# All cached key and value pages fetched by SP, with one load of four page numbers a unit

### Which function is being tuned?

```python
k_past = cache_k[l][page_table].reshape(bs, n_pages * PAGE_SIZE, AT_HEADS, AT_DH)
v_past = cache_v[l][page_table].reshape(bs, n_pages * PAGE_SIZE, AT_HEADS, AT_DH)
xs, ss, ksn, vsn = hybrid_layer(xs, c_sample, PAST_LEN, state_hgrn[l], k_past, v_past, lb_all[l], *w)
# in hybrid_layer
k_all = jnp.concatenate([k_past.astype(k.dtype), k], axis=1)
v_all = jnp.concatenate([v_past.astype(v.dtype), v], axis=1)
o_b = moba_attend(q, k_all, v_all, pos).reshape(B, T, AT_WIDTH)
# in moba_attend: scores of the own block and of the 3 best past blocks, one softmax, then
o = jnp.einsum('bhqkl,bhqkld->bhqd', p_sel, v_sel) + jnp.einsum('bhql,bqlhd->bhqd', p_own, v_own)
```

### Which lines change?

SP fetches all four pages of every unit. A unit's four page numbers are read by one load with four values (for values with a stride of one row of the table), and this load stands ahead of the wait for the slot. ScalarE and GpSimd fetch no cached pages any more, and TensorE waits on one semaphore a value unit.

```diff
-    def load_values(queue, u, j, which, landed, group):
-
-        for q in which:
-            pg = queue.value_load(pgt[0:1, bass.ds(u + (q * NPG + 3 * NPG * group), 1)], min_val=0, max_val=pools["cache_v"].shape[1] - 1)
-            queue.dma_start(ring[:, KV_SLOT[j], q * 512:(q + 1) * 512], pools["cache_v"][0, bass.ds(pg, 1), :, :].rearrange("o p n -> p (o n)"))\
-                .then_inc(sem(f"{landed}{j}"), 16)
-
-    def load_pages(queue, pool, b, j, which, landed):
-
-        for q in which:
-            pg = queue.value_load(pgt[0:1, bass.ds(b * NPG + (4 * j + q), 1)], min_val=0, max_val=pools[pool].shape[1] - 1)
+    def page_numbers(first, step):
+
+        at = pgt[0:1, bass.ds(first, 4)] if step == 1 else pgt[0:1, bass.ds(first, 3 * step + 1)][:, ::step]
+        return nc.values_load_multi_w_load_instructions(at, engines=[mybir.EngineType.SP], min_val=0, max_val=pools["cache_k"].shape[1] - 1)[1]
+
+    def load_pages(queue, pool, pages, j, landed):
+
+        for q, pg in enumerate(pages):
             queue.dma_start(ring[:, KV_SLOT[j], q * 512:(q + 1) * 512], pools[pool][0, bass.ds(pg, 1), :, :].rearrange("o p n -> p (o n)"))\
                 .then_inc(sem(f"{landed}{j}"), 16)
...
             for j in range(4):
+                pages = page_numbers(4 * j, 1)
                 sp.wait_ge(sem("lo_split"), 2 * (NW - NSLOT + j + 1))
-                load_pages(sp, "cache_k", 0, j, range(3), "k_landed")
+                load_pages(sp, "cache_k", pages, j, "k_landed")
             with sp.Fori(1, NSEQ) as b:
                 for j in range(4):
+                    pages = page_numbers(b * NPG + 4 * j, 1)
                     sp.wait_ge(sem("key_slots"), b * 4 + (j - 3))
-                    load_pages(sp, "cache_k", b, j, range(3), "k_landed")
+                    load_pages(sp, "cache_k", pages, j, "k_landed")
...
                     for j in range(4):
+                        pages = page_numbers(r * 4 + (j + 3 * NPG * group), NPG)
                         sp.wait_ge(sem("value_slots"), r * 4 + (j - 3))
-                        load_values(sp, r * 4 + j, j, range(2), "v_landed", group)
+                        load_pages(sp, "cache_v", pages, j, "v_landed")
...
-            for j in range(4):
-                pool.wait_ge(sem("key_slots"), 4 * NSEQ - 3 + j)
-                load_values(pool, j, j, [3], "v3_landed", 0)
-            for group in range(2):
-                with pool.Fori(4 * group + (group == 0), 4 * group + 4) as r:
-                    for j in range(4):
-                        pool.wait_ge(sem("value_slots"), r * 4 + (j - 3))
-                        load_values(pool, r * 4 + j, j, [3], "v3_landed", group)
...
-                    load_pages(act, "cache_k", b, j, [3], "k_landed")
...
-                    load_values(act, 4 * b + j, j, [2], "v_landed", b // 4)
...
-                pe.wait_ge(sem(f"v_landed{j}"), 48 * (b + 1))
-                pe.wait_ge(sem(f"v3_landed{j}"), 16 * (b + 1))
+                pe.wait_ge(sem(f"v_landed{j}"), 64 * (b + 1))
```

More of the change, by code:

```diff
@@ L297, in _ @@
             for j in range(4):
+                pages = page_numbers(4 * j, 1)
                 sp.wait_ge(sem("lo_split"), 2 * (NW - NSLOT + j + 1))
-                load_pages(sp, "cache_k", 0, j, range(3), "k_landed")
+                load_pages(sp, "cache_k", pages, j, "k_landed")
             with sp.Fori(1, NSEQ) as b:
                 for j in range(4):
+                    pages = page_numbers(b * NPG + 4 * j, 1)
                     sp.wait_ge(sem("key_slots"), b * 4 + (j - 3))
-                    load_pages(sp, "cache_k", b, j, range(3), "k_landed")
+                    load_pages(sp, "cache_k", pages, j, "k_landed")
             for j in range(4):
+                pages = page_numbers(j, NPG)
                 sp.wait_ge(sem("key_slots"), 4 * NSEQ - 3 + j)
-                load_values(sp, j, j, range(2), "v_landed", 0)
+                load_pages(sp, "cache_v", pages, j, "v_landed")
             sp.wait_ge(sem("kt_used"), 4 * NSEQ)
@@ L539, in _ @@
             hi_a(19)
[L541 to L547, removed]
-                    load_pages(act, "cache_k", b, j, [3], "k_landed")
             hi_a(20)
-            act.wait_ge(sem("table_landed"), 16)
-            keys(0, 0)
             evac_in(9, 19)
@@ L558, in _ @@
             act.activation(vtok[0:TSA, 2, :], ps[0:TSA, 6, :], ACT.Copy).then_inc(sem("v_tok"), 1)
-            keys(0, 1)
             act.activation(proj[:, HF:HF + 4, :], proj[:, HF:HF + 4, :], ACT.Sigmoid).then_inc(sem("sig_f"), 1)
-            keys(0, 2)
             evac_in(10, 21)
-            keys(0, 3)
             act.wait_ge(sem("k_turned_tok"), 1)
@@ L576, in _ @@
             act.activation(hkt[:, :, :], proj[:, HF:HF + 4, :], ACT.Ln).then_inc(sem("logf"), 1)
-            keys(1, 0, 1)
             act.wait_ge(sem("b_ready"), 1)
             act.activation(hqt[:, :, :], hb[:, :, :], ACT.Exp).then_inc(sem("eb"), 1)
-            keys(1, 2)
             act.wait_ge(sem("kd_ready"), 1)
@@ L592, in level_exp @@
                 act.activation(hx[li % 2][:, :, 0:r], hx[li % 2][:, :, 0:r], ACT.Exp).then_inc(sem("lv_exp"), 1)
-            keys(1, 3)
             level_exp(0)
-            keys(2, 0)
             scores(0)
             level_exp(1)
-            keys(2, 1, 2, 3)
             act.wait_ge(sem("h_turned"), 1)
@@ L605, in _ @@
             act.activation(hvs[:, :, :], ps[0:TSA, 7, :].rearrange("p (h d) -> p h d", h=HH), ACT.Copy).then_inc(sem("h_tok"), 1)
-            keys(3, 0)
             scores(1)
@@ L610, in _ @@
                 if b > 2:
-                    keys(b + 1, 0)
                     scores(b - 1)
@@ L614, in _ @@
                         level_exp(2 * b - 3)
-                keys(b + 1, 1, 2)
                 if 2 * b - 2 < 7:
                     level_exp(2 * b - 2)
-                keys(b + 1, 3)
             scores(6)
[L621 to L627, removed]
-                    load_values(act, 4 * b + j, j, [2], "v_landed", b // 4)
-            value_pages(0, 0)
             act.wait_ge(sem("d_done"), 1)
             act.activation(D0[:, :, :], ps[:, 2, :].rearrange("p (h d) -> p h d", h=HH), ACT.Copy).then_inc(sem("d0_ready"), 1)
-            value_pages(0, 1, 2, 3)
             scores(7)
@@ L640, in _ @@
                 act.activation(S[:, b, :], S[:, b, :], ACT.Exp, bias=stat[:, 304 + b:305 + b], accum_out=stat[:, 320 + b:321 + b]).then_inc(sem("s_exp"), 1)
-            value_pages(1, 0, 1, 2, 3)
-            value_pages(2, 0, 1, 2)
             act.wait_ge(sem("o_done"), 1)
@@ L648, in _ @@
             act.activation(hx[0][:, :, :], hb[:, :, :], ACT.Square).then_inc(sem("o_sq"), 1)
-            value_pages(2, 3)
-            value_pages(3, 0)
             act.wait_ge(sem("o_sum"), 1)
@@ L654, in _ @@
             act.activation(hx[1][:, :, SAMP], ps[:, 6, 0:HH * TSA].rearrange("p (h d) -> p h d", h=HH), ACT.Sqrt, scale=1.0 / DK, bias=C("eps")).then_inc(sem("o_root"), 1)
-            value_pages(3, 1, 2)
             act.wait_ge(sem("state_p"), 1)
@@ L666, in _ @@
             for h in range(AH + 1):
[L667 to L670, removed]
                 if h == 5:
```

### What does the profiler show before the change?

How to read it: one execution, slowest core, us unless ns; L and a number is a source line. 1 busy time by engine, 2 the same in 40 slices (tenths; PEclk the granted TensorE clock), 3 DMA queues, 4 the chain that set the end, 5 groups by cost and what they waited for, 6 DMA issues and landing times.

```text
span 799.5 us, 13906 instructions
## 1 busy us (share of the span) xinstructions
PE 713.2 (89%) x5179; PEld 624.9 (78%) x5179; DVE 411.5 (51%) x494; ACT 263.7 (33%) x374; POOL 87.5 (11%) x127
## 2 busy tenths in 40 slices
PE   4669999999898999994997878995599999999995
PEld 1268998999888999993542337994599999999994
DVE  0553224237396777767237735657644535453426
ACT  1244234344461111003021223344354645432422
POOL 2040000010130256100111110000300000000000
PEclk9879999999999999997657998998799999999997
DMA  9866886882577678786859899651155465544301
GB/s 324 302 259 227 317 299 231 317 297 93 177 212 229 206 235 233 236 269 175 314 173 347 281 375 357 220 178 35 52 158 166 151 188 158 177 132 160 130 1 60
DMA packets 94260, 168.88 MB, mean 211 GB/s; under 512 B 6449, under 2 KB 37865, under 8 KB 91010
## 3 DMA queue, kind: packets, MB, share of 16 engines
q1 hardware_dynamic: 76562, 137.68, 50.8%
q10 hardware_dynamic: 14368, 19.86, 8.2%
q0 software_dynamic: 3280, 10.64, 3.5%
HBM read 163.44 MB, written 4.72 MB: 210 GB/s over the span
## 4 chain that ended last, share of the span: by engine, by line
PE 79%; DVE 9%; DMA 6%; SPq 2%; ACT 2%; issue 1%; POOL 0%; ACTq 0%; DVEq 0%
PE ps L1236 17%; PE ps L1237 17%; PE ps L1238 17%; PE ps L1363 14%; DMA ring<-cache_v 3%; PE ps L1247 3%; PE ps L1377 3%; PE ps L1408 2%; DMA ring<-w_in 2%; DMA ring<-w_ada 1%; DVE KT L927 1%; SPq L262 1%; PE ps L1439 1%; PE ps L1291 1%; PE ps L1568 1%
## 5 line engine op out<-in xcount | busy, mean ns | idle before, releaser
L1236 PE MATMUL ps<-h_hi,w_hi 128*128 128x288 f32 x704 | 211.9, 301 | 18.8 <-POOL h_lo L378 18.8
L806 DVE TENSOR_TENSOR w_lo<-ring,w_hi 128x1024 fp32r<-128x1024 f32 (+1 forms) x128 | 152.8, 1222 | 147.4 <-ACT w_hi L485 147.3
L1237 PE MATMUL ps<-h_lo,w_hi 128*128 128x288 f32 x704 | 209.4, 297 | 0.0
L1238 PE MATMUL ps<-h_hi,w_lo 128*128 128x288 f32 x704 | 208.5, 296 | 0.0
L485 ACT ACTIVATE w_hi<-ring 128x1024 fp32r<-128x1024 f32 (+1 forms) x128 | 129.9, 1042 | 163.7 <-PE ps L1238 85.5
L1236 PEld LDWEIGHTS ps<-h_hi,w_hi 128*128 128x128 f32 x704 | 133.6, 190 | 26.4 <-issue 14.1
L1238 PEld LDWEIGHTS ps<-h_hi,w_lo 128*128 128x128 f32 x704 | 134.2, 191 | 0.0
L1237 PEld LDWEIGHTS ps<-h_lo,w_hi 128*128 128x128 f32 x704 | 133.9, 190 | 0.1
L1363 PE MATMUL ps<-KT,Wq 128*128 128x128 f32 x1024 | 121.2, 280 | 7.4 <-DVE KT L927 7.4
L1363 PEld LDWEIGHTS ps<-KT,Wq 128*128 128x128 f32 x1024 | 118.9, 196 | 8.6 <-issue 4.1
L927 DVE STREAM_TRANSPOSE KT<-ring 128x2048 f32<-128x2048 f32 x32 | 73.9, 2308 | 36.6 <-PE ps L1363 36.2
(11 more groups left out here) (282 smaller groups left out, 818.0 us busy)
## 6 DMA issues: line engine op xcount, KB each, us to landing
ring<-w_ada SPq DMA_DIRECT2D x24, 1024.0 KB, 6.6
ring<-cache_k SPq DMA_DIRECT2D x96, 256.0 KB, 3.5
ring<-w_in SPq DMA_DIRECT2D x22, 1024.0 KB, 10.1
ring<-w_gu SPq DMA_DIRECT2D x44, 512.0 KB, 4.7
ring<-cache_v SPq DMA_DIRECT2D x64, 256.0 KB, 5.4
ring<-w_down SPq DMA_DIRECT2D x10, 1024.0 KB, 5.0
ring<-cache_k ACTq DMA_DIRECT2D x32, 256.0 KB, 3.5
ring<-cache_v POOLq DMA_DIRECT2D x32, 256.0 KB, 5.8
```

The lines of the kernel that those rows point to most:

```text
L806: dve.tensor_tensor(w_lo[:, par, k, :], slot4(s)[:, k, :], w_hi[:, par, k, :].bitcast(F32), ALU.subtract).then_inc(sem("lo_split"), 1)
L1236: pe.matmul(dst, h, x_hi, start=first, stop=False)
L1237: pe.matmul(dst, h, x_lo, start=False, stop=False)
L1238: return pe.matmul(dst, l, x_hi, start=False, stop=last)
```

### How fast was the old version?

| what | value |
|---|---|
| median of 3 runs | 799.46 us (792.03 to 802.95) |
| profiled execution, its own time | 801.46 us |
| its span | 799.5 us |
| TensorE matmul busy in the span | 713.2 us (89%) |
| VectorE, ScalarE, GpSimd busy | 411.5, 263.7, 87.5 us |
| moved by the DMA engines | 168.88 MB, mean 211 GB/s |
| key stage, roughly | 236 to 364 us |
| softmax of the cached scores, roughly | 364 to 378 us |
| value stage, roughly | 378 to 484 us |

### Did it help?

Run time went up by 3.0%.

The changed kernel takes 823.39 us (median of 4 runs, 820.88 to 825.16) against 801.05 us (median of 4 runs) for the kernel before beside it: ratio 1.0299, 95% interval 1.0215 to 1.0384. It is slower by some 3%, about 22 us; the forecast was 795 us.

The account below looks back on a forecast made before the run. The prediction took bandwidth to bound the value stage, 2.8 us a unit against SP's 2.6 us. Page order and a freed ScalarE were to return 4 us of 10 to 16 us idle: 795 us, range 785 to 804.

Parts of the forecast that it names:

- the key stage does not move: Key stage: TensorE has no gap (40.00 of 40 us busy), so transfer issue order is off the path; SP does not become the limit.
- the price of the load: Value stage, on SP: one load 0.71 us plus four issues of 0.47 us make 2.6 us a unit.
- that bandwidth is the limit: Value stage: its end runs at 379 GB/s, 2.8 us a unit of 1.05 MB, and bandwidth stays the limit after the change.
- where SP waits for the slot the load is hidden: Value stage, on SP: the load, 0.71 of 2.6 us a unit, is hidden where SP waits for the slot.
- the way to the other side: Value stage: a single queue fails to saturate transfers; 0.8 us more on 28 units, 22 us, 821 us; slower by over 2% 0.04.
- one queue can be enough: Value stage: SP alone fetches a unit in 2.6 us, under the 2.8 us of the bandwidth.
- the order of the pages: Value stage: pages landing strictly unit by unit help return a guessed 4 us of TensorE's 10 to 16 us idle time.

### Why was the prediction wrong?

**The main cause.** SP became the limit of the value stage by its serial work: the load, the checks and the issues, one after another on its sequencer. The forecast priced that work at 2.6 us a unit of four pages, under the 2.8 us that it took for the bandwidth; it measured 4.18 us. On three queues the kernel before had fetched a unit about every 3.4 us, SP alone fetched one about every 4.2 us, so the transfers of the stage fell from 297 to 245 GB/s and the stage grew from 105.7 to 128.9 us: 23.2 us, or 0.83 us on each of the 28 units that follow the first four. It is shown by removal: with the range checks of the page numbers left out, and nothing else changed, SP's unit fell to 3.13 us and the kernel took 799.79 us instead of 823.39.

**Right: the key stage does not move.** The forecast said that TensorE has no gap there and that SP does not become the limit. The stage's matmuls end at 363.9 in both kernels. SP still waited 35.3 us on VectorE's transposes there, against 37.1 before. The forecast's reason, that four pages would cost SP less than the 3.5 us of three, was not right: with a load of four neighbours, as the key stage has it, a unit cost 3.60 us where it was measured, in the value stage of the kernel with a second copy of the page table.

**Wrong: the price of the load.** The forecast took one load of four numbers to cost what a load of one had cost, 0.71 us up to the issue, and came to 0.71 + 4 x 0.47 = 2.6 us a unit, just under the 2.8 us of the bandwidth. But those 0.71 us were 0.26 us of load, about 0.25 us of checking that one number against the size of the pool, and 0.2 us of address work. Only the load instruction is shared by four numbers; the check comes once for each, 1.07 us a unit in the changed trace, and with the checks left out the unit was 1.05 us shorter. Issues cost 0.51 us each, not 0.47, which adds 0.15 us. Load, checks, the way to the first issue and four issues make 0.87 + 1.07 + 0.21 + 2.03 = 4.18 us.

**Put at nothing: the layout of the numbers.** The page numbers of a value unit lie 16 apart in the table, and the strided load of four took 0.87 us; the load of four neighbours, in the key stage, took 0.30. With a second copy of the table in unit order the load took 0.30 us in the value stage too, the unit 3.60 us, and the kernel 810.53 us. The Trainium skill gives a floor of about 600 ns for a `tensor_load` (DMA: Bandwidth & Descriptors, Latency and other measured facts). This case's trace does not agree: 0.26 to 0.30 us for one number or four neighbours, 0.87 for four with a stride.

**Wrong: that bandwidth is the limit.** The forecast took the 379 GB/s of the last 24 us, 2.8 us for a unit of 1.05 MB, as the limit of the whole stage, and measured SP's work against it. Over the whole stage the kernel before moved 297 GB/s. In one stretch of it TensorE had no gap while the transfers moved 177 GB/s (kernel before: us, busy time of PE, PEld, DVE, ACT, POOL, then PEclk, DMA share, GB/s):

```profile
400.00:420.00 20.00, 20.00 (x76) 8.64 (x72) 7.09 (x10) 5.22 (x8) 2.15 (x4) 0.61 0.57 177
```

Without range checks and with the numbers side by side, SP waited 29.1 us for slots that TensorE frees, and transfers were 5% of the chain between 377 and 472 us. So TensorE shares in setting the pace, and the loss is 0.83 us a unit, not 4.18 - 2.8 = 1.4. In the last 24 us, too, the chain of the kernel before ran through SP's loads and issues from 460.41 to 469.99 before it came to the transfer of 7.71 us; the forecast drew its limit from that transfer and the 379 GB/s alone.

**Wrong: "where SP waits for the slot the load is hidden".** It is, but a queue that limits a stage does not wait. SP's waits for value slots fell from 36.6 us to 7.2, one wait, so the load stood ahead of the wait and still cost its full time on the path.

**Right in kind, too lightly weighed: the way to the other side.** The forecast named 0.8 us more a unit and 821 us as its strongest way to be slower, and gave slower by over 2% a chance of 0.04. A 2.6 us sum that runs 0.2 us under the limit, with a load instruction that no row showed, deserved a far wider range. That 821 came so close to 823.39 is luck in part: no row stood behind the 0.8, SP's unit came out 1.6 us above its sum, and the stage lost only 0.83 us a unit, since it had run at about 3.4 us a unit before.

**Right: one queue can be enough.** With no range checks and the numbers side by side, SP's unit was 2.57 us, near the 2.6 us that the forecast had summed up for the kernel with its checks, SP waited for slots again, and the kernel took 796.98 us: a little faster than before (ratio 0.9958, interval 0.9931 to 0.9985). So one queue is no handicap by itself; it moved 308 GB/s in the value stage, where the three queues of the kernel before had moved 297. The Trainium skill says that the queues of SP and of ScalarE each own a ring on each of the same 16 DMA engines and are no DMA engines of their own (DMA: Bandwidth & Descriptors, Queues, rings and completion order); the 308 GB/s of the one queue agree. How much of the small gain comes from the order of the pages, and how much from a ScalarE without register work, was not separated.

**Moving the pages alone would have been worse.** With all pages on SP but one load for each page behind the wait, a unit took 4.79 us and the kernel 845.59 us (one run). The shared load won back part of what the move cost.

### What carries over to other kernels?

Add up a queue's serial work for one unit (load, check of each number, wait, each issue) and compare it with the time in which the stage takes up a unit (here about 3.4 us before the change, not the 2.8 us of the bandwidth at its best): a second and third queue are worth keeping as long as one queue's sum is larger. Price a multi-value load by its parts, since checks come once for each value, and keep the values that are loaded together side by side. A load ahead of a wait is free only while there is a wait.

### What did the runs show that was not expected?

- A register load of four neighbouring numbers takes 0.30 us, hardly more than of one (0.26 to 0.28 us), while four numbers 16 apart take 0.87 us.
- A range check of one number costs SP about 0.26 us (1.05 us for four), nearly as much as the load, and half as much as issuing a transfer of 256 KB (0.51 us).
- TensorE's granted clock over the value stage (a mean of stretches at 1.2 and at 2.4 GHz) was 0.77 before, 0.70 in the changed kernel, where TensorE waits longer for pages, 0.59 in the kernel with one load a page and 0.81 in the fastest. Its busy time there rose from 91.1 to 102.0 us with the same 480 matmul instructions. Whether the waits bring the clock down was not tried. A lower clock alone does not explain the loss: with the page numbers side by side it was 0.71 and TensorE busy for 99.7 us, and the stage was still 15.3 us shorter than in the changed kernel.
